# Low-rank and read-out products of an RWKV-7 / attention layer with zero-padded operands

**Trace summary.** One profiled execution on the slowest core, in us unless ns is written; L12 is line 12 of the kernel. 1 busy time (PEld: TensorE's weight loads), 2 busy tenths in 40 slices (PEclk: granted clock), 3 DMA queues, 4 the chain that ended last, 5 costly groups with the idle time before them and its releaser, 6 DMA issues.

```text
span 634.8 us, 10763 instructions; the slowest of 8 cores (613.5 to 634.8 us)
## 1 busy us (share of the span) xinstructions
PE 584.3 (92%) x4055; PEld 508.4 (80%) x4055; DVE 440.9 (69%) x874; ACT 326.4 (51%) x603; POOL 193.6 (30%) x155
## 2 busy tenths in 40 slices
PE   0699999999857999999999999999998899999996
PEld 0588888889745878888888788888887799999995
DVE  1797877864497677978788687974642457777775
ACT  4565212122745776686768766756721653333332
POOL 0300312210146353444426152633000153443441
PEclk9959999999988899999999999999999988888888
DMA  8996699845300010000200020002023699999200
GB/s 240 336 345 193 189 274 277 258 182 198 114 0 1 10 38 31 1 10 1 68 2 1 1 69 2 1 1 99 3 68 132 195 322 341 347 344 349 92 1 33
DMA packets 16546, 82.02 MB, mean 129 GB/s; under 512 B 1648, under 2 KB 2416, under 8 KB 13680
## 3 DMA queue, kind: packets, MB, share of 16 engines
q1 hardware_dynamic: 16496, 81.34, 38.6%
HBM read 80.81 MB, written 0.52 MB: 128 GB/s over the span
## 4 chain that ended last, share of the span: by engine, by line
PE 77%; DVE 13%; issue 4%; ACT 4%; DMA 2%; SPq 0%; DVEq 0%; ACTq 0%
PE ps L1114 75%; DMA X<-xF 2%; DVE sh L842 2%; DVE Xf L901 1%; DVE Lm L889 1%; DVE Tr L892 1%; PE ps L1196 1%; DVE sqa L629 1%; DVE Km L890 1%; PE ps L1394 0%; DVE pe__109 L821 0%; ACT L561 0%; DVE sm L804 0%; DVE km L734 0%; DVE sm L810 0%
## 5 line engine op out<-in xcount | busy, mean ns | idle before, releaser
L1114 PEld LDWEIGHTS ps<-h,slot 128*128 128x128 f32 x704 | 95.9, 217 | 3.5 <-issue 1.7
L1114 PE MATMUL ps<-h,slot 128*128 128x130 f32 x704 | 96.3, 303 | 1.5 <-DVE h L996 1.5
L1108 POOL TENSOR_TENSOR dlo<-slot,dhi 128x1024 fp32r<-128x1024 f32 x22 | 52.0, 2363 | 133.1 <-ACT dhi L601 133.1
L471 ACT ACTIVATE XR<-ps 128x512 fp32r<-128x512 f32 x144 | 78.9, 598 | 12.6 <-PE ps L1114 10.4
L648 DVE SCALAR_TENSOR_TENSOR junk<-adat,cond 128x1024 f32<-128x1024 f32 x40 | 61.0, 1525 | 17.3 <-DMA adat<-adaw 15.3
L842 DVE SCALAR_TENSOR_TENSOR sh<-sh,pend,ps 64x64 f32<-64x64 f32 x128 | 35.7, 279 | 36.0 <-PE ps L1114 33.9
L1114 PE MATMUL ps<-XR,Pm 128*128 128x256 f32 (+1 forms) x320 | 55.7, 297 | 0.0
L1087 POOL TENSOR_TENSOR Tr<-Tr,con 128x256 fp32r<-128x256 f32 x32 | 23.3, 728 | 105.0 <-DVE Tr L892 105.0
L1040 POOL TENSOR_TENSOR wlo<-wraw,whi 128x1024 fp32r<-128x1024 f32 x9 | 23.5, 2611 | 101.6 <-ACT whi L348 101.6
L880 DVE TENSOR_TENSOR Pm<-ps,con 128x256 fp32r<-128x256 f32 x80 | 33.3, 422 | 22.4 <-PE ps L1114 21.1
L606 ACT ACTIVATE gu<-ps,vec 128x128 f32<-128x128 f32 x44 | 17.8, 455 | 57.5 <-PE ps L1114 57.5
(11 more groups left out here) (237 smaller groups left out, 1333.4 us busy)
## 6 DMA issues: line engine op xcount, KB each, us to landing
slot<-wffn SPq DMA_DIRECT2D x22, 1536.0 KB, 20.2
adat<-adaw SPq DMA_DIRECT2D x40, 512.0 KB, 7.7
wring<-wown SPq DMA_DIRECT2D x5, 1024.0 KB, 6.3
wraw<-wpre SPq DMA_DIRECT2D x9, 512.0 KB, 6.7
X<-xF SPq DMA_DIRECT2D x4, 1024.0 KB, 12.6
adas<-adaw SPq DMA_DIRECT2D x8, 512.0 KB, 14.3
wo<-wout SPq DMA_DIRECT2D x4, 1024.0 KB, 4.9
con<-consts SPq DMA_DIRECT2D x1, 736.0 KB, 11.2
```

What stands on the lines that cost most here:

```text
L471: act.activation(XR[:, 4 * g + 2 * b:4 * g + 2 * b + 2, :, :].rearrange("p a b c -> p (a b c)"), ps[:, 2 * g + b, :], ACT.Copy).then_inc(s ...
L1108: pool.tensor_tensor(dlo[:, f % 4, :], slots[f % RING][:, 2 * D:], dhi[:, f % 4, :].bitcast(F32), ALU.subtract).then_inc(sem("dlo"), 1)
L1114: return pe.matmul(dst, lhsT, rhs, start=start, stop=stop, skip_group_check=True)
```

**Starting point.**

- time, median of 3 runs: 637.18 us (636.63 to 638.07)
- the profiled execution's own time: 636.57 us
- its span, core 1 (spans of the 8 cores: 613.5 to 634.8): 634.8 us
- PE busy: 584.3 us, 92%
- DVE busy: 440.9 us, 69%
- ACT busy: 326.4 us, 51%
- POOL busy: 193.6 us, 30%
- chain that ended last, by engine: PE 77%, DVE 13%, ACT 4%, issue 4%

**Computes.**

```python
w_log = -jax.nn.softplus(-(w0 + jnp.tanh(w_lo) @ w_up)) - 0.5     # w_lo: 32 columns
decay = jnp.exp(-jnp.exp(f32(w_log)))
a = jax.nn.sigmoid(a0 + a_lo @ a_up)                              # a_lo: 32 columns
k = k * (1 + (a - 1) * k_a)
def step(state, inp):
    r_t, w_t, k_t, v_t, a_t, b_t = inp
    sa = jnp.einsum('bhvk,bhk->bhv', state, a_t)
    state = (state * w_t[:, :, None, :] + sa[..., None] * b_t[:, :, None, :]
             + v_t[..., None] * k_t[:, :, None, :])
    return state, jnp.einsum('bhvk,bhk->bhv', state, r_t)         # the read-out
```

**Modification.** The rounded low-rank weights and their remainders become one tile each, `[128, 2, 128]`: slice `n` holds the rows of product `n` (decay or rate) and zero in the other 64 rows, which are written once. The two buffers by `j % 2` become one. The product then takes all 128 rows. For the read-out, GpSimd makes two copies of `rP` with one head's rows set to zero by a 0/1 column, and one product of 128 columns takes both heads of a chunk, in place of two products of 64 columns from 64 rows each. The results lie in PSUM by chunk and then by head. Some semaphores share a name after the change.

```diff
-        lwhi, lwlo = zip(*(row(130 + n, 0, 131 + n, (f"lwhi{n}", [P, P], F32R), (f"lwlo{n}", [P, P], F32R)) for n in range(2)))
+        lwhi, lwlo = row(2, 0, 4, ("lwhi", [P, 2, P], F32R), ("lwlo", [P, 2, P], F32R))
+        rPz = at("rPz", 154.25, [P, 2, QW])
...
             def lora_split(j):
 
                 dve.wait_ge(sem(f"lw_in{j % 2}"), 16 * (j // 2 + 1))
-                need(dve, "lora_mm", 4 * (j - 1))
-                step(dve.tensor_copy(lwhi[j % 2][:, :], lw[j % 2][:, 0, :]))
+                need(dve, "lora_mm", 4 * j)
+                for n in range(2):
+                    r = HALVES[n]
+                    step(dve.tensor_copy(lwhi[r, n, :], lw[j % 2][r, 0, :]))
                 done()
-                dve.tensor_tensor(lwlo[j % 2][:, :], lw[j % 2][:, 0, :], lwhi[j % 2][:, :].bitcast(F32), ALU.subtract).then_inc(sem("lora_parts"), 1)
+                for n in range(2):
+                    r = HALVES[n]
+                    last = dve.tensor_tensor(lwlo[r, n, :], lw[j % 2][r, 0, :], lwhi[r, n, :].bitcast(F32), ALU.subtract)
+                last.then_inc(sem("lora_parts"), 1)
...
+            for n in range(2):
+                dve.memset(lwhi[HALVES[1 - n], n, :].bitcast(F32), 0.0)
+                dve.memset(lwlo[HALVES[1 - n], n, :].bitcast(F32), 0.0)
             lora_split(0)
...
                         for hh in range(2):
-                            dve.wait_ge(sem("ar_mm"), 2 * j + 2)
-                            dve.tensor_tensor(aro[:, hh, :, :], ps[:, 7, hh * QW:(hh + 1) * QW].rearrange("p (c t) -> p c t", t=CH), bc(con[:, C_UP * P:C_UP * P + CH], QCH), ALU.mult).then_inc(sem("aro"), 1)
+                            dve.wait_ge(sem("ar_mm"), j + 1)
+                            dve.tensor_tensor(aro[:, hh, :, :], ps[:, 7, 0:QCH * P].rearrange("p (c h t) -> p h c t", h=2, t=CH)[:, hh, :, :], bc(con[:, C_UP * P:C_UP * P + CH], QCH), ALU.mult).then_inc(sem("aro"), 1)
...
-                need(pool, "ar_mm", 2 * j)
+                need(pool, "ar_mm", j)
...
-                    pool.tensor_tensor(chunks(rP[:, j % 2, :]), chunks(rfr[:, j, :]), pb[:, NCH - QCH:, 1:CH + 1], ALU.mult)
+                    pool.tensor_tensor(chunks(rP[:, j % 2, :]), chunks(rfr[:, j, :]), pb[:, NCH - QCH:, 1:CH + 1], ALU.mult).then_inc(sem("rP"), 1)
+                    pool.wait_ge(sem("rP"), j + 1)
+                    for hh in range(2):
+                        pool.tensor_scalar(rPz[:, hh, :], rP[:, j % 2, :], blk[:, hh * CH:hh * CH + 1], None, ALU.mult)
...
             def lora(it, n, bank=7):
                 j, par = unit(it)
-                r = slice(0, 2 * DL) if n == 0 else slice(2 * DL, 2 * (DL + IL))
                 pe.wait_ge(sem("lora_parts"), j + 1)
-                mm(ps[:, bank, :], lwhi[j % 2][r, :], plr[r, toks(par)])
-                mm(ps[:, bank, :], lwlo[j % 2][r, :], plr[r, toks(par)], start=False).then_inc(sem("lora_mm"), 1)
+                mm(ps[:, bank, :], lwhi[:, n, :], plr[:, toks(par)])
+                mm(ps[:, bank, :], lwlo[:, n, :], plr[:, toks(par)], start=False).then_inc(sem("lora_mm"), 1)
...
-                    for hh in range(2):
-                        r = HALVES[hh]
-                        need(pe, "ar_mm", 2 * j + 1 if hh else 0)
-                        for i in range(QCH):
-                            c = NCH - QCH + i
-                            last = mm(ps[:, 7, hh * QW + i * CH:hh * QW + (i + 1) * CH], kb[r, c, :, :].rearrange("p k t -> p (k t)"), rP[r, j % 2, i * CH:(i + 1) * CH], start=(hh == 0 and i == 0))
-                        last.then_inc(sem("ar_mm"), 1)
+                    for i in range(QCH):
+                        c = NCH - QCH + i
+                        last = mm(ps[:, 7, i * P:(i + 1) * P], kb[:, c, :, :].rearrange("p k t -> p (k t)"), rPz[:, :, i * CH:(i + 1) * CH], start=(i == 0))
+                    last.then_inc(sem("ar_mm"), 1)
```

More of the change, by code:

```diff
@@ L130, in row @@
             return made
-        vec, omu, mod, modA, omka, ccol, sbias = row(0, 0, 4, ("vec", [P, V_N]), ("omu", [P, NPRE + 1 + NJ]),
+        vec, omu, mod, modA, omka, ccol, sbias = row(0, 0, 2, ("vec", [P, V_N]), ("omu", [P, NPRE + 1 + NJ]),
             ("mod", [P, NADA]), ("modA", [P, 2 * KT]), ("omka", [P, 1]), ("ccol", [P, KT]), ("sbias", [P, KT]))
@@ L426, in _ @@
             act.wait_ge(sem("own_copied"), G_TILE)
-            act.activation(asq[:, :], aqk[:, :], ACT.Square).then_inc(sem("qsq"), 1)
+            act.activation(asq[:, :], aqk[:, :], ACT.Square).then_inc(sem("q_norm"), 1)
             for n in range(4):
@@ L434, in _ @@
             act.preload_act_table_set(LOGS)
-            act.wait_ge(sem("qn_mm"), 1)
+            act.wait_ge(sem("qv_mm"), 1)
             log(asd[:, :], two(4), bias=vec[:, V_EPS:V_EPS + 1], scale=1.0 / HD)
-            act.activation(asd[:, :], asd[:, :], ACT.Exp, scale=-0.5).then_inc(sem("qsd"), 1)
+            act.activation(asd[:, :], asd[:, :], ACT.Exp, scale=-0.5).then_inc(sem("q_norm"), 1)
             kk_norm(0, bank=2)
@@ L478, in ln_rsd @@
                 w = len(range(NJ)[GRP[g]]) * TOK
-                act.wait_ge(sem("yvar_mm"), g + 1)
+                act.wait_ge(sem("ystat_mm"), 2 * g + 2)
                 log(aa[0][:, 0:w], ps[:, 7, 0:w], bias=vec[:, V_LEPS:V_LEPS + 1], scale=1.0 / HD)
@@ L784, in _ @@
             squares_low(0)
-            dve.wait_ge(sem("qsd"), 1)
+            dve.wait_ge(sem("q_norm"), 2)
             for part, cols, g in ((0, slice(0, 4 * QW), V_QG), (1, slice(4 * QW, 4 * QW + KW), V_KG)):
@@ L790, in _ @@
                                          op0=ALU.mult, op1=ALU.mult).then_inc(sem("qn"), 1)
-            dve.wait_ge(sem("v_mm"), 1)
+            dve.wait_ge(sem("qv_mm"), 2)
             dve.tensor_copy(vna[:, :, :], ps[:, V_BANK, 0:QCH * P].rearrange("p (a b) -> p a b", b=P)).then_inc(sem("vn"), 1)
@@ L852, in ln_centre @@
                 w = len(range(NJ)[GRP[g]]) * TOK
-                dve.wait_ge(sem("ymean_mm"), g + 1)
+                dve.wait_ge(sem("ystat_mm"), 2 * g + 1)
                 dve.scalar_tensor_tensor(out=sg[0][:, 0:w], in0=ps[:, 7, 0:w], scalar=-1.0 / HD, in1=flat(Y, GRP[g]),
@@ L1218, in _ @@
             own_tile(G_TILE)
-            pe.wait_ge(sem("qsq"), 1)
+            pe.wait_ge(sem("q_norm"), 1)
             pe.wait_ge(sem("con_in"), 16)
@@ L1224, in _ @@
                 last = mm(ps[:, 4 + hf, :], blk, asq[:, hf * HALF:(hf + 1) * HALF])
-            last.then_inc(sem("qn_mm"), 1)
+            last.then_inc(sem("qv_mm"), 1)
             pe.wait_ge(sem("lora_ev"), 4)
@@ L1228, in _ @@
                 last = pe.transpose(ps[:, V_BANK, e * P:(e + 1) * P], av[:, e * CH:e * CH + P], ident)
-            last.then_inc(sem("v_mm"), 1)
+            last.then_inc(sem("qv_mm"), 1)
             kk_sum(0, bank=2)
@@ L1304, in ln_mean @@
                 w = len(range(NJ)[GRP[g]]) * TOK
-                mm(ps[:, 7, 0:w], blk, flat(Y, GRP[g])).then_inc(sem("ymean_mm"), 1)
+                mm(ps[:, 7, 0:w], blk, flat(Y, GRP[g])).then_inc(sem("ystat_mm"), 1)
             def ln_var(g):
@@ L1309, in ln_var @@
                 w = len(range(NJ)[GRP[g]]) * TOK
-                mm(ps[:, 7, 0:w], blk, aa[0][:, 0:w]).then_inc(sem("yvar_mm"), 1)
+                mm(ps[:, 7, 0:w], blk, aa[0][:, 0:w]).then_inc(sem("ystat_mm"), 1)
             pe.wait_ge(sem("pads"), 3)
```

**Estimate beforehand.** TensorE was taken as the bound in the eight units between about 210 and 440 us. Read-out -3, low-rank calls -1 and weight split +1.5 summed to -2.5 us: 634.6 us predicted, range 631.8 to 638.0.

**Effect.** New time over old: 0.9972, so close to no change.

The changed kernel takes 635.61 us (median of 20 runs) beside 637.35 us before: ratio 0.9972, 95% interval 0.9965 to 0.998, a gain of 1.8 us. Times are medians of all runs, while a ratio and its interval leave out the runs in which the cores of one die were granted a lower clock than those of the other, so the two can differ a little.

A forecast was written before the change was run, and what follows sets the result against it.

The forecast's parts named there:

- The read-out's six products on the full array: Decayed read-out, per head pair: six full-array records replace 12 taking 1.81 us, need about 0.8 us and save about 1.0 us.
- these 4 us: Read-out saving over four head pairs, about 1.0 us each; VectorE's queued level masks and evacuations hide part, leaving 3 us.
- The low-rank calls: Low-rank products: if part of 0.66 us is the 64-row to 128-row weight change, 13 calls save some 0.1 us each, 1 us.
- The weight split: Before an even unit's first mask: four VectorE operations replace two; three splits in the loop cost up to 1.5 us.
- GpSimd's two further multiplications: Extra GpSimd work per head pair, claimed to delay only things needed a unit later.
- The path to a slower kernel: GpSimd's added 1.2 us in four units delays VectorE's masks; with splits +6 against 3 us gain, about 640 us.

**Why the prediction was right, and where its steps were off.**

**Main cause of the result.** The read-out products on the full array end 1 us sooner in each of four head pairs, but only the last pair keeps it. In the other three, GpSimd's next product, released sooner, slows a VectorE step, and TensorE waits 0.95 us for what comes behind that step. Alone, this part brings 1.3 us (636.05 beside 637.34 us, ratio 0.9981). The low-rank part alone makes no difference that was measured (ratio 0.9998, 0.9987 to 1.001). In the traces its products gain 2.6 us and the split of the weights takes 1.75 us of that back; cores with like stretches at half clock show 0.4 to 0.7 us left. Together 1.8 us were measured. The forecast was 634.6 us and faster; 635.61 us were measured, inside the range.

**The read-out's six products on the full array take about 0.8 us, which saves 1 us per head pair.** Right: 0.77 us from the first record to the next product, and 0.98 us kept in the last pair.

**Of these 4 us, VectorE's queue hides some and 3 us are left.** This step failed, in size and cause. Alone the read-out part brought 1.3 us. In the first three pairs everything came back, by a mechanism the forecast didn't have there: GpSimd's next product `kb` waits only for the read-out products. Released 1 us sooner, it ran beside VectorE's step `t`, which then took 1.77 us in place of 0.68 us, and TensorE waited 0.95 us for the state. With GpSimd held until `t` is done, one wait and nothing else, the kernel took 632.95 us in place of 635.61: the three gains were there, 1.03 us each in the trace. The Trainium skill, "SBUF — State Buffer", section "Who interferes with whom", says that a VectorE instruction with two SBUF inputs contends with a GpSimd instruction that reads SBUF, and calls the port pair that they share an exclusive lock. The trace agrees: `t` and `kb` read two SBUF tiles each; `kb` was itself 1.66 us long in place of 1.28, and `t` ended 0.55 us after it.

**The low-rank calls save 0.1 us in each of 13, 1 us in all, if the change between 64-row and 128-row weights falls away.** The mechanism was right, the size was off: 12 calls in the units gained 2.6 us, about 0.22 us each. By start times some 0.1 us of a call's gain lies ahead of its first record, 0.1 us between its two records and up to 0.1 us behind them, so the change costs on the way into 64 rows as well as out of them. The Trainium skill, "TensorEngine Tiling (Array Packing)", section "Key Properties", says that a change of the tiling mode drains TensorE. No run shows that a 64-row product among 128-row ones is such a change of mode, but the trace agrees in kind: two records of 512 columns over 128 rows took 0.63 us between products of 64 rows and 0.52 us between products of 128.

**The weight split, four VectorE operations in place of two, costs up to 1.5 us at the heads of three units.** A unit is one pass over a head pair and half of the frames. Right, a little low: 0.55 to 0.64 us each, 1.75 us. With the split moved away, the wait at two heads fell from 0.87 to 0.17 us. The operations over 64 partitions cost as much as those over 128 (0.23 and 0.29 us), so halving the rows halved nothing.

**GpSimd's two further multiplications delay nothing needed soon.** Right for the end: they take 1.5 us per pair, and with the read-out part alone no loss shows where they run. The path to a slower kernel that the forecast named, GpSimd holding up VectorE, did occur, but through work that was there before and now starts earlier.

**The sum.** -3 - 1 + 1.5 = -2.5 us was forecast; the parts are about -1.3 (read-out), -2.6 (low-rank calls), +1.75 (split) and +0.2 (start of unit 0), -1.95 us in the two traces with the same clock; 1.8 us less was measured. Errors of +1.7 us (read-out) and -1.6 us (low-rank calls) cancelled, so that the total came near is in part luck.

**What to carry to other kernels.**

Before shortening work on the bottleneck engine, list what its end releases, and look up in the timeline what those instructions will then run beside; here one wait on the right semaphore was worth more than the whole change. A small product of 64 rows alone among products of 128 rows pays for the change of rows on both sides, so zero rows can be cheaper than a smaller product. An elementwise operation cut in two by partitions cost twice here, 0.46 us in place of 0.21.

**What the runs showed of the hardware that was not expected.**

VectorE operations that read one SBUF tile are held up by GpSimd too: with the split moved, two roundings of 64x128 took 2.43 us beside GpSimd's products and 0.46 us elsewhere. In the changed kernel one such rounding at the head of unit 0 took 2.3 us on every core; on core 6 it ran from 201.73 to 204.06 us, beside a GpSimd product from 201.59 to 203.97 us. Before, the remainder took 2.4 us at that place on seven of the eight cores.

In unit 0 TensorE often waits, and its granted clock falls to half (1.2 GHz) a second time on most cores. Core 1 before and core 5 after, the time at full clock just ahead of that stretch and the stretch itself; columns: stretch in us, its length, busy us of PE, PEld, DVE, ACT, POOL (instructions), granted clock, DMA share, GB/s:

```profile
194.70:205.00 10.30, 7.45 (x55) 5.56 (x51) 9.30 (x14) 7.95 (x15) 7.14 (x6) 1.00 0.01 2
205.00:211.80 6.80, 6.80 (x34) 6.80 (x33) 4.39 (x11) 4.29 (x8) 3.96 (x4) 0.50 0.00 0
```

```profile
193.80:204.10 10.30, 6.60 (x47) 4.54 (x45) 9.03 (x15) 7.85 (x14) 7.13 (x6) 1.00 0.01 2
204.10:214.30 10.20, 10.20 (x48) 10.20 (x48) 7.17 (x13) 6.26 (x12) 5.61 (x4) 0.50 0.00 1
```

TensorE was busy 6.60 of the 10.3 us ahead of it in place of 7.45, and the clock came back later. Core 2 after, busy 6.80 us there, had a stretch of only 3.4 us, so what else decides stays open. The stretch costs time: from the first low-rank product to the first read-out product the cores of the changed kernel needed 75.0 us without it, 76.1 us with 3.4 us of it, 77.8 us with 6.9 and 78.2 or 78.3 us with 10.2, a spread larger than the whole measured gain. A stretch of 10.2 us appeared on 7 of 24 cores with the new split at the heads and on none of 16 with the old one. Whether the split in unit 0 causes it stays open.
